# Causal attention of a two-layer block: heads of a pair alternated, value matmuls on column tiles, sums taken from the exponential, unrolled

## The diff under test

The units of a pair alternate between its two heads, block by block. Scores have three PSUM banks and run three units ahead; transposes have two banks; the probabilities and their transposes have four SBUF buffers each (`conv` and `quarters`). The exponential also gives the row sums (`accum_out`); VectorE takes the reciprocal of a 128x1 column and multiplies the unit's probabilities by it ahead of the transposes. The value matmuls of the two heads of one block are issued in turn, each with a stationary side of 64 columns, writing the lower and the upper 64 rows of one PSUM bank; VectorE copies the pair's output to `h`. The columns of ones, the reciprocals of 64x128 and the products behind them are gone. The loop over pairs is unrolled. VectorE masks and reduces unit n, then normalises unit n-2; ScalarE does the exponential of unit n, then the copy of unit n-2.

```diff
-        def sums_dve(dve, A, p, n, bank, lower, at, evac, before):
-            hs, sums = (slice(0, HD), slice(HD, P)) if lower else (slice(HD, P), slice(0, HD))
-            qs = slice(at * P, (at + 1) * P)
-            dve.wait_ge(S["pv_done"], A.at(p) + (n + 1))
-            wait(dve, evac, before)
-            dve.reciprocal(rstd[hs, qs], ps[sums, bank, qs]).then_inc(S["o_inv"], 1)
...
-        def mla_pass(l):
...
+        class MlaUnit:
+            def __init__(self, l, p, n):
+                self.b, self.a, self.par = n // 2, n % 2, p % 2
+                self.u = p * MLA_UNITS + n
+                self.at = U_MLA[l] + self.u
+                self.head = l * MLA_HEADS + 2 * p + self.a
+                self.pair = l * PAIRS + p
+                self.w = (self.b + 1) * P
+                self.biased = B_MLA[l] + self.u + 1
+                self.scores = ps[:, 3 + self.u % 3, 0:self.w]
+                self.turned = ps[:, 6 + self.u % 2, 0:self.w]
+                self.prob = conv[:, self.u % 4, 0:self.w]
+                self.probT = quarters[:, self.u % 4, 0:self.w]
+                self.c = slice(self.u % 4, self.u % 4 + 1)
...
         def mla_pe(pe, l):
...
-            pe.wait_ge(S["ones_ready"], l + 1)
-
-            def pair(p, half, par, first, last):
-                q0, q1, k, v = mla_project(pe, l, p + 1, 1 - par)
-                att_pe(pe, A, p, half, par, first, last, {} if last else {0: q0, 1: q1, 3: k, 4: v})
-            pairs_loop(pe, PAIRS, pair)
+
+            def scores(un):
+                wait(pe, "p_done", un.at - 2 if un.u >= 3 else first)
+                if un.b == 0:
+                    pe.wait_ge(S["q_evac"], un.head + 1)
+                    pe.wait_ge(S["k_evac"], un.pair + 1)
+                s = 2 * un.par + un.a
+                pe.matmul(un.scores, qT[:, s, un.b * P:un.w], kT[:, s, 0:un.w], start=True, stop=True).then_inc(S["sc_done"], 1)
+
+            def turn(un):
+                pe.wait_ge(S["mla_pn"], l * PAIRS * MLA_UNITS + un.u + 1)
+                if un.u >= 2:
+                    pe.wait_ge(S["pt_ready"], un.at - 1)
+                for kb in range(un.b + 1):
+                    kk = slice(kb * P, (kb + 1) * P)
+                    mm = pe.transpose(un.turned[:, kk], un.prob[:, kk], ident)
+                mm.then_inc(S["pt_done"], 1)
+
+            def values(un, un2):
+                pe.wait_ge(S["pt_ready"], un2.at + 1)
+                if un.b == 0:
+                    pe.wait_ge(S["v_evac"], un.pair + 1)
+                    wait(pe, "o_evac", 2 * un.pair)
+                for kb in range(un.b + 1):
+                    for v in (un, un2):
+                        mm = pe.matmul(ps[heads_of(v.a), 2, un.b * P:un.w], vT[:, un.par * QB + kb, 2 * v.a * VD:2 * v.a * VD + VD],
+                                       v.probT[:, kb * P:(kb + 1) * P], start=kb == 0, stop=kb == un.b)
+                mm.then_inc(S["pv_done"], 2)
+
+            for un in units[:3]:
+                scores(un)
+            for p in range(PAIRS):
+                q0, q1, k, v = mla_project(pe, l, p + 1, (p + 1) % 2)
+                fill = {0: q0, 1: q1, 3: k, 4: v} if p + 1 < PAIRS else {}
+                for n in range(MLA_UNITS):
+                    u = p * MLA_UNITS + n
+                    if n % 2 and u >= 3:
+                        values(units[u - 3], units[u - 2])
+                    if u + 3 < len(units):
+                        scores(units[u + 3])
+                    turn(units[u])
+                    if n in fill:
+                        fill[n]()
+            values(units[-2], units[-1])
...
         def mla_dve(dve, l):
...
+            def top(un):
+                dve.wait_ge(S["sc_done"], un.at + 1)
+                edge = un.scores[:, un.b * P:un.w]
+                dve.tensor_tensor(edge, edge, K("causal"), ALU.add).then_inc(S["biased"], 1)
+                dve.wait_ge(S["biased"], un.biased)
+                dve.tensor_reduce(nmax[:, un.c], un.scores, AX.X, ALU.max, negate=True).then_inc(S["nm_ready"], 1)
+
+            def normalise(un):
+                dve.wait_ge(S["p_done"], un.at + 1)
+                dve.reciprocal(inv_of[:, un.c], psum_of[:, un.c]).then_inc(S["mla_inv"], 1)
+                dve.wait_ge(S["mla_inv"], pn0 + un.u + 1)
+                dve.tensor_scalar(un.prob, un.prob, inv_of[:, un.c], None, ALU.mult).then_inc(S["mla_pn"], 1)
+
+            def out(p):
+                dve.wait_ge(S["pv_done"], U_MLA[l] + (p + 1) * MLA_UNITS)
+                dve.tensor_copy(h[:, p, :], ps[:, 2, :]).then_inc(S["o_evac"], 2)
+
+            evac_q(0, 0)
+            evac_q(0, 1)
+            for un in units:
+                p, n = divmod(un.u, MLA_UNITS)
+                top(un)
+                if un.u >= 2:
+                    normalise(units[un.u - 2])
+                if n == 4:
+                    if p > 0:
+                        out(p - 1)
+                    if p + 1 < PAIRS:
+                        evac_q(p + 1, 0)
+                elif n == 5 and p + 1 < PAIRS:
+                    evac_q(p + 1, 1)
+            normalise(units[-2])
+            normalise(units[-1])
+            out(PAIRS - 1)
 
         def mla_act(act, l):
...
+            def exps(un):
+                act.wait_ge(S["nm_ready"], un.at + 1)
+                if un.u >= 4:
+                    act.wait_ge(S["pt_done"], un.at - 3)
+                act.activation(un.prob, un.scores, ACT.Exp, bias=nmax[:, un.c], accum_out=psum_of[:, un.c]).then_inc(S["p_done"], 1)
+
+            def copy(un):
+                act.wait_ge(S["pt_done"], un.at + 1)
+                if un.u >= 4:
+                    act.wait_ge(S["pv_done"], U_MLA[l] + (un.u - 4) // 2 * 2 + 2)
+                act.activation(un.probT, un.turned, ACT.Copy).then_inc(S["pt_ready"], 1)
+
+            evac_k(0)
+            evac_v(0)
+            for un in units:
+                p, n = divmod(un.u, MLA_UNITS)
+                exps(un)
+                if un.u >= 2:
+                    copy(units[un.u - 2])
+                if n == 6 and p + 1 < PAIRS:
+                    evac_k(p + 1)
+                elif n == 7 and p + 1 < PAIRS:
+                    evac_v(p + 1)
+            copy(units[-2])
+            copy(units[-1])
...
-                pool.memset(vT[:, :, VD:2 * VD], 1.0).then_inc(S["ones_ready"], 1)
```

More of the change, by code:

```diff
@@ L285, in build @@
                      "conv_base", "conv_tap", "xbc_ready", "silu_ready", "glu_ready",
-                     "h_ready", "raw_used", "half_ready", "rest_ready", "gh_ready", "g_ready", "ang", "trig", "rope_done", "kpe_mul", "kpe_ready", "q_proj", "q_evac", "k_evac", "v_evac", "o_inv", "o_evac",
-                     "ones_ready", "sc_done", "biased", "max_raw", "nm_ready", "p_done", "ri_ready", "pn_done", "pt_done",
+                     "h_ready", "raw_used", "half_ready", "rest_ready", "gh_ready", "g_ready", "ang", "trig", "rope_done", "kpe_mul", "kpe_ready", "q_proj", "q_evac", "k_evac", "v_evac", "o_evac",
+                     "mla_inv", "mla_pn", "sc_done", "biased", "max_raw", "nm_ready", "p_done", "ri_ready", "pn_done", "pt_done",
                      "pt_ready", "pv_done", "dt_a", "dt_d", "tcol", "xs_t", "xd_evac", "xd2_ready", "b_t", "b_evac", "cb_done",
@@ L833, in build, with mla_units @@
         INV_SWA = INV_NA + PAIRS * NA_UNITS
-        I_MLA = [l * PAIRS * MLA_UNITS for l in range(LAYERS)]
-        def mla_pass(l):
[L839 to L852, removed]
+        class MlaUnit:
[12 more added lines that the diff above has]
+                self.c = slice(self.u % 4, self.u % 4 + 1)
+        def mla_units(l):
+            return [MlaUnit(l, p, n) for p in range(PAIRS) for n in range(MLA_UNITS)]
         def mla_project(pe, l, p, par):
@@ L891, in mla_pe @@
         def mla_pe(pe, l):
-            A = mla_pass(l)
+            units = mla_units(l)
+            first = U_MLA[l]
             pe.wait_ge(S["normed"], N[l]["kv"].done)
@@ L922, in mla_dve, with evac_q @@
         def mla_dve(dve, l):
-            A = mla_pass(l)
-            def evac_q(p, par, a):
+            units = mla_units(l)
+            pn0 = l * PAIRS * MLA_UNITS
+            def evac_q(p, a):
                 dve.wait_ge(S["q_proj"], 2 * (l * PAIRS + p) + a + 1)
[L928 to L954, removed]
@@ L955, in mla_dve @@
-            pairs_loop(dve, PAIRS, pair)
+                dve.tensor_tensor(qT[:, 2 * (p % 2) + a, :], ps[:, a, :], rope_q[:, :], ALU.mult).then_inc(S["q_evac"], 1)
+            def top(un):
[4 more added lines that the diff above has]
+                dve.tensor_reduce(nmax[:, un.c], un.scores, AX.X, ALU.max, negate=True).then_inc(S["nm_ready"], 1)
@@ L957, in mla_act, with evac_k @@
+            normalise(units[-1])
+            out(PAIRS - 1)
         def mla_act(act, l):
-            A = mla_pass(l)
+            units = mla_units(l)
             lin = L["mla", l]
-            def evac_k(p, par):
+            def evac_k(p):
+                par = p % 2
```

(7 more changed lines are left out.)

## The program it belongs to

```python
def mla_attention(c_q, c_kv, k_rope, q_norm, w_uq, kv_norm, w_ukv, cos, sin):
    b, s, _ = c_q.shape                                   # s = 512, 16 heads
    q = (rmsnorm(c_q, q_norm) @ w_uq).reshape(b, s, MLA_HEADS, QK_NOPE + QK_ROPE)
    kv = (rmsnorm(c_kv, kv_norm) @ w_ukv).reshape(b, s, MLA_HEADS, QK_NOPE + V_DIM)
    k_nope, v = kv[..., :QK_NOPE], kv[..., QK_NOPE:]      # 64 and 64 wide
    ...
    for i in range(s // Q_BLOCK):                         # 4 blocks of 128 queries
        q0 = i * Q_BLOCK
        kend = q0 + Q_BLOCK
        sc = (jnp.einsum('bqhd,bkhd->bhqk', q_nope[:, q0:kend], k_nope[:, :kend])
              + jnp.einsum('bqhr,bkr->bhqk', q_pe[:, q0:kend], k_pe[:, :kend]))
        sc = sc.astype(jnp.float32) * scale
        mask = (q0 + jnp.arange(Q_BLOCK))[:, None] >= jnp.arange(kend)[None, :]
        pr = jax.nn.softmax(jnp.where(mask, sc, -jnp.inf), axis=-1).astype(v.dtype)
        outs.append(jnp.einsum('bhqk,bkhd->bqhd', pr, v[:, :kend]))
    return jnp.concatenate(outs, axis=1).reshape(b, s, D_ATTN)
```

## Baseline

| | |
|---|---|
| time, median of 3 runs | 4146.08 us (4143.06 to 4148.96) |
| the profiled execution | 4143.13 us, span 4141.0 us |
| TensorE busy (PE) | 3838.1 us, 93% of the span |
| VectorE busy (DVE) | 2253.5 us, 54% |
| ScalarE busy (ACT) | 1733.0 us, 42% |
| GpSimd busy (POOL) | 1596.7 us, 39% |
| causal attention, layer 0 | about 227 to 392 us from the span's start |
| in a 20.30 us stretch of it (303.3 to 323.6 us) | PE busy 19.90, DVE 16.63, ACT 8.81 us; granted clock 1.00 |
| causal mask of one unit, L748 | 296 ns |
| row maximum of one unit, L751, 128 / 256 / 384 / 512 columns | 291 / 424 / 557 / 691 ns |
| exponential of one unit, L783, 128 / 256 / 384 / 512 columns | 365 / 473 / 580 / 687 ns |

### Profiler output for the unedited kernel

The page is one execution under the profiler, slowest core; times in us unless marked ns, Lnnn a source line. Parts: engine busy times, 40 slices in busy tenths (PEclk is TensorE's granted clock), DMA queues, the critical chain, the costliest instruction groups (busy, mean ns, idle before and its releaser), DMA issues.

```text
span 4141.0 us, 57461 instructions
## 1 busy us (share of the span) xinstructions
PE 3838.1 (93%) x19930; PEld 3087.0 (75%) x19930; DVE 2253.5 (54%) x3068; ACT 1733.0 (42%) x2790; POOL 1596.7 (39%) x838
## 2 busy tenths in 40 slices
PE   6998789999989988899999799999999979899999
PEld 5866577788878666777888576778878977667887
DVE  2478741577535786415765774743235757563224
ACT  3544533333335445333333432744344543463333
POOL 3401453455434024534554313034553144105553
PEclk9999899999999998999999899999999999999999
DMA  3210132355222101323553232113223532002222
GB/s 114 92 61 31 46 112 77 123 181 177 98 81 92 57 31 46 117 72 132 178 176 107 83 106 92 63 62 107 96 92 107 182 118 71 21 16 82 96 96 87
DMA packets 107740, 391.14 MB, mean 94 GB/s; under 512 B 11953, under 2 KB 12081, under 8 KB 107185
## 3 DMA queue, kind: packets, MB, share of 16 engines
q1 hardware_dynamic: 88704, 321.95, 23.3%
q10 hardware_dynamic: 16416, 57.62, 4.1%
q0 software_dynamic: 2448, 9.24, 0.6%
HBM read 386.67 MB, written 2.10 MB: 94 GB/s over the span
## 4 chain that ended last, share of the span: by engine, by line
PE 78%; DVE 10%; ACT 4%; POOL 4%; issue 3%; DMA 0%; ACTq 0%; DVEq 0%; POOLq 0%
PE ps L531 20%; PE ps L533 19%; PE ps L532 19%; PE ps L690 2%; PE ps L1789 2%; PE ps L869 2%; POOL arena_parts L499 2%; PE ps L712 2%; PE ps L1799 2%; DVE conv L433 2%; PE ps L378 1%; PE ps L1817 1%; ACT arena_parts L491 1%; DVE rstd L396 1%; PE ps L1513 1%
## 5 line engine op out<-in xcount | busy, mean ns | idle before, releaser
L499 POOL TENSOR_TENSOR arena_parts<-ring,arena_parts 128x1024 fp32r<-128x1024 f32 x490 | 1179.7, 2408 | 1841.0 <-ACT arena_parts L491 1635.4
L491 ACT ACTIVATE arena_parts<-ring 128x1024 fp32r<-128x1024 f32 x580 | 613.2, 1059 | 1472.1 <-PE ps L533 1373.7
L532 PE MATMUL ps<-arena_parts 128*128 128x512 f32 (+1 forms) x3256 | 1222.1, 375 | 0.0
L531 PE MATMUL ps<-h_parts,arena_parts 128*128 128x512 f32 x2256 | 901.6, 400 | 53.2 <-issue 32.5
L533 PE MATMUL ps<-h_parts,arena_parts 128*128 128x512 f32 x2256 | 884.0, 392 | 0.0
L1315 DVE SCALAR_TENSOR_TENSOR conv<-ps,cols,conv 128x511 f32<-128x511 f32 (+3 forms) x536 | 377.7, 705 | 683.7 <-ACT conv L1328 475.3
L532 PEld LDWEIGHTS ps<-arena_parts 128*128 128x128 f32 x3256 | 623.6, 192 | 106.8 <-issue 2.9
L531 PEld LDWEIGHTS ps<-h_parts,arena_parts 128*128 128x128 f32 x2256 | 426.6, 189 | 164.6 <-issue 41.7
L533 PEld LDWEIGHTS ps<-h_parts,arena_parts 128*128 128x128 f32 x2256 | 426.6, 189 | 90.8
L531 PE MATMUL ps<-quarters_parts,arena_parts 128*128 128x512 f32 (+1 forms) x880 | 331.1, 376 | 33.8 <-POOL arena_parts L1408 27.5
L533 PE MATMUL ps<-quarters_parts,arena_parts 128*128 128x512 f32 (+1 forms) x880 | 327.5, 372 | 0.0
(11 more groups left out here) (258 smaller groups left out, 6207.7 us busy)
## 6 DMA issues: line engine op xcount, KB each, us to landing
ring<-in_stream SPq DMA_DIRECT2D x612, 512.0 KB, 3.3
ctx<-in_mod ACTq DMA_DIRECT2D x48, 512.0 KB, 3.3
sq<-in_mod ACTq DMA_DIRECT2D x48, 512.0 KB, 3.2
sq<-in_bias POOLq DMA_DIRECT2D x8, 512.0 KB, 4.6
conv<-in_bias POOLq DMA_DIRECT2D x8, 512.0 KB, 4.5
arena<-in_mem ACTq DMA_DIRECT2D x2, 1024.0 KB, 4.8
out_y<-x ACTq DMA_DIRECT2D x8, 256.0 KB, 2.7
x<-in_x SPq DMA_DIRECT2D x4, 256.0 KB, 4.7
```

The source lines that it names most:

```text
L491: act.activation(w_high[:, t % 2, :], ring[:, t % RING, :], ACT.Copy).then_inc(S["h_ready"], 1)
L499: eng.tensor_tensor(w_rest[:, t % 2, :], ring[:, t % RING, :], w_high[:, t % 2, :].bitcast(F32), ALU.subtract)\
L531: pe.matmul(out, w_h, x_h, start=start, stop=False)
L532: pe.matmul(out, w_h, x_r, start=False, stop=False)
```

## Measured

The edit hardly moved the run time (-0.37%).

The kernel after takes 4130.63 us, the median of six runs (4129.23 to 4131.37), against 4145.74 us for the kernel before in the same comparison: a ratio of 0.9963, 95% interval 0.9950 to 0.9976, about 15 us less. The profiled execution has a span of 4128.5 us, where it was 4141.0. Over the whole span TensorE is busy for 3829.2 us (3838.1 before), VectorE for 2176.4 (2253.5), ScalarE for 1748.4 (1733.0).

The account below looks back on a forecast made before the run. TensorE was taken as the bound in both causal attention stages; -5 us from 14 steady pairs and -10 us from two stage ends summed to about -15 us: 4131 us, range 4112 to 4152.

Parts of the forecast that it names:

- column tiles, per pair: Value matmuls of the causal attention: 40 instructions at 0.054 instead of 0.111 us, 4.4 us become about 2.2 us a pair.
- new waits less the old idle time, per pair: Reciprocal and product between exponential and transpose: 2.5 us a pair uncovered, for 0.6 us idle before; net +1.9 us.
- steady pair: Attention pair away from a stage's end: net -0.3 to -0.4 us, over 14 pairs -5 us.
- end of a layer's attention: Reciprocal backlog gone, waits of 5.0 and 3.3 us; with shorter matmuls and new drains, 5 us saved a layer.
- three uncovered places a pair: TensorE waiting for the product chain: about 0.6 us at the first unit, 0.4 at the fourth, 1.2 at the seventh.
- The other side: Chain exposed in more places than counted, 1.5 us more a pair, time 4155 us; slower was given 0.14.

## Looking back

### Why the prediction was right in the sum and wrong in its parts

The prediction was 4131 us and the time is 4130.63. The agreement comes from errors that cancelled. Rebuilt from what was measured:

| term | predicted | measured |
|---|---|---|
| column tiles, per pair | -2.2 us | -1.0 us |
| new waits less the old idle time, per pair | +1.9 us | +1.1 us (1.66 measured, less 0.55 by difference) |
| steady pair | -0.3 to -0.4 us | +0.1 us |
| end of a layer's attention | -5 us | -7.9 and -8.4 us |
| whole kernel | -15 us | -15.1 us |

**The main cause of the gain is VectorE's backlog at the end of each attention stage.** In the kernel before, eight reciprocals of 64x128 (0.95 us each) per pair trailed the value matmuls, and at the end of a layer the last four stood ahead of the next stage's first VectorE step, for which TensorE waited 5.0 us. With only these reciprocals shortened to one column, so that most sums are not inverted, and nothing else changed, the old kernel took 4125.26 us against 4144.63, ratio 0.9951 (0.9935 to 0.9968); the stretch from the last query projection to the second group of transposes of the next stage fell from 40.2 and 40.8 us to 31.9 and 32.0 us, and the stretch ahead of it, the steady part, stayed at 139.7 us (139.8 before). With the whole change it is 32.3 and 32.4 us, and the steady part 139.9 and 139.7 us.

**The end of a stage: the step was mis-sized.** The prediction took 5 us a layer: two waits of layer 0, 5.0 us for the next stage's VectorE step and 3.3 us (two times) for the output of the pair before, together 8.3 us, less 3 us for new waits in the last pair. In layer 0 idle time did fall by just 5.0 us (9.38 to 4.41), for new waits came: 2.6 us for products, 0.8 us for the next stage's VectorE step, 0.7 us for a copy on ScalarE and 0.3 us for the pair's output. What was left out is TensorE's busy time, which fell by 2.9 us there and by 4.5 us in layer 1, where idle time fell by 3.9 us. About 1.5 and 3.1 us of that are the granted clock: in layer 0 of the kernel before it was 1.00 up to the wait of 5.0 us and 0.51 just behind it; in layer 1 it was 0.54 from 1519.9 to 1523.6 us, behind waits of 1.4 and 0.5 us, and 0.50 just behind the wait of 4.1 us. With the reciprocals shortened it was 1.00 throughout both ends, and the same matmuls took that much less (one traced execution of each kernel). That this kernel gained 8.3 us in layer 0, as much as the two waits add up to, is chance: 1.5 us of waiting remained, and the clock gave 1.5 us. The remaining 1.4 us of either layer are the difference in TensorE's busy time between the kernel with short reciprocals and the kernel after (29.31 and 27.89 us in layer 0), whose value matmuls are shorter.

**Column tiles: the step was mis-sized.** The prediction took 40 value instructions at 0.111 us before and 0.054 after, by the pace inside a run of eight and a run of 16. It left out what stands at the edges of a run. Giving the kernel after its full-width value matmuls back (head after head, the first head's output lost) cost 13 us (4143.61 us) and 1.0 us a pair: 1.66 us more in the value groups, 0.77 us less in the score matmuls behind them. The groups show both edges: 4, 8, 12 and 16 instructions on tiles took 0.37, 0.59, 0.81 and 1.03 us, which is 0.16 us beside 0.054 us for each, and the score matmul behind each group took 0.19 us more. At the first full-width matmul behind the tiles the weight load starts together with the matmul and not ahead of it. The Trainium skill, TensorEngine Tiling (Array Packing), Key Properties, says that changing the tiling mode drains TensorE. The trace agrees, with 0.17 us between the last 64-column load and the next full-width load and 0.19 us added to each score matmul. A pair changes over and back four times, for runs as short as four instructions. Such a run gained nothing: 0.37 us and 0.19 us behind it, against 0.45 us at full width.

**The new waits: right in kind, too many and too long.** The prediction counted three uncovered places a pair, 2.5 us in all. The trace has two, at the first and the seventh unit. TensorE stands idle 0.37 and 0.76 us there, where the prediction had 0.6 and 1.2 us, and with what the restart costs they are worth 1.66 us a pair. The 1.66 us are measured by moving one VectorE step: with each product issued ahead of the next mask and maximum, a pair took 18.74 us instead of 20.40, TensorE was busy throughout, and the kernel took 4106.20 us. The fourth unit was covered. The product was over-sized as well: for 512 columns it took 0.49 us, and the prediction had 0.62. So what the column tiles saved, 1.0 us, went into a new wait of 1.66 us in place of 0.55 us, and the steady pair stands 0.1 us worse. The 0.55 us are what is left of the old pair (20.29 less 18.74 and 1.0 us), and no run isolates them: 0.40 us is idle time in the trace of before, and anything that the unrolling or the new order of the heads does is in the rest.

**The other side, a chain exposed in more places and 4155 us, did not come**: it was exposed in two places a pair, where three had been counted.

Not all that the ends gave arrives in every trace. Layer 0's attention already starts 1.3 us earlier (217.2 against 218.5 us), ahead of any changed matmul. In the state-space stage behind it the lead of the kernel after falls from 9.1 us at its second group of transposes to 7.7 us at its first value matmul (410.3 against 418.1 us) and 5.7 us at its last (457.0 and 462.7 us). Up to the first value matmul the granted clock differs: in the kernel after it was 0.50 from 399.6 to 413.2 us, with TensorE busy throughout and for 9.35 of the 9.6 us before, and six matmuls there took 2.93 us that took 1.56 us in the kernel before, whose clock was 1.00 from 398.5 to 413.0 us. The last 2 us of the loss are not traced. In layer 1 the lead of 14 us is kept (1598.6 and 1584.0 us). The profiled spans differ by 12.5 us, the medians by 15.1.

### What to carry to other kernels

An engine that TensorE does not wait for in the steady loop can still own the loop's end: look at what work it has piled up when the stage finishes, and at who needs it next. When a change puts a new step between two engines, ask which independent step stands ahead of it in that engine's order; here the product behind the next unit's maximum cost more (1.66 us a pair) than the column tiles gave (1.0 us), and exchanging the two made the kernel 24 us faster. Price side-by-side matmuls by the run between two full-width neighbours, not by the pace inside a long run.

### What the runs showed of the hardware that I had not expected

- Leaving column tiles for the full array cost 0.19 us on the next matmul, whatever its width: scores of 128, 256, 384 and 512 columns took 0.43, 0.64, 0.84 and 1.05 us in the chain behind a value group with tiles, and 0.24, 0.45, 0.65 and 0.86 us behind one without.
- Two heads on different column tiles, issued one after the other and not in turn, overlapped by about 0.4 us (an estimate): runs of eight took 0.59 us either way, runs of 16 took 1.51 us against 1.03 alternated and 1.78 at full width.
- A short wait cost more than its idle time: 1.13 us of idle time a pair were worth 1.66 us. Of the difference 0.43 us stand at the transposes behind the waits, whose first weight load starts with them and not ahead: four took 0.65 us, and 0.44 us in the kernel without the wait; one took 0.33 us, and 0.11 us.
- The granted clock was at half in places where TensorE had been waiting (0.51 just behind the wait of 5.0 us) and also in one where it had been busy for 9.35 of 9.6 us. The same matmuls at the two ends took 1.5 and 3.1 us less where the clock stayed full.
